# Eight K units moved one by one into the state-space groups, V into the last group's tail, V's transpositions in banks 4 and 5

## What was changed

Group g, from 1 on, takes K unit g - 1 between its first x unit and its z unit; K unit 7 stands behind the last group. The steps of the last group, which stood between K units, stand between the V units, and so do the `vt` steps. `vt` uses banks 4 and 5 alone; it waits for the T steps ahead of it in the order, and T waits for the `vt` adds ahead of it. `kadd` and `vadd` go to GpSimd's queue, at "keep" (ahead of the C units) and at "rows3" (end of group 0), and have a semaphore each. "rows6" stands in group 1. The tile `vx` lies elsewhere.

```diff
@@ list_units
     for g in range(GROUPS):
         add("B", g)
         add("x", (g, 0))
+        if g:
+            add("K", g - 1)
         add("z", g, width=GW)
         add("x", (g, 1))
-    for m in range(KT):
-        add("K", m)
+    add("K", KT - 1)
@@ make_schedule
-        unit("x", (g, 0), [second] + some(g - 1, ("T", g - 1, 0), ("T", g - 1, 1)) + [first] + some(g - 2, ("Y", g - 2)) + some(g - 3, ("YT", g - 3)))
+        unit("x", (g, 0), [second] + some(g - 1, ("T", g - 1, 0), ("T", g - 1, 1)) + [first] + some(g - 2, ("Y", g - 2)) + some(g - 3, ("YT", g - 3)) + [("rows6",)] * (g == 1))
+        if g:
+            unit("K", g - 1)
...
-    after_k = {0: [("conv2",) + late.pop(), ("S", b - 1), ("Sown", b - 1)], 1: [("T", b, 0), ("T", b, 1), ("Y", b - 1), ("YT", b - 2)],
-               2: [("T", b, 2), ("T", b, 3), ("Yr", b - 1)], 3: [("T", b, 4), ("L", b), ("Yn", b - 1)], 4: [("S", b), ("Sown", b)],
-               5: [("Y", b), ("YT", b - 1), ("Yr", b)], 6: [("Yn", b), ("rows6",)], 7: [("YT", b)]}
+    unit("K", KT - 1, [("conv2",) + late.pop(), ("S", b - 1), ("Sown", b - 1)])
+    after_v = {0: [("T", b, 0), ("T", b, 1), ("Y", b - 1), ("YT", b - 2)], 1: [("T", b, 2), ("T", b, 3), ("Yr", b - 1)],
+               2: [("vt", 0), ("T", b, 4), ("L", b), ("Yn", b - 1)], 3: [("S", b), ("Sown", b), ("vt", 1)],
+               4: [("Y", b), ("YT", b - 1), ("Yr", b), ("vt", 2)], 5: [("Yn", b), ("vt", 3)], 6: [("YT", b), ("vt", 4)],
+               7: [("vt", 5), ("vt", 6)]}
     for m in range(KT):
-        unit("K", m, after_k[m])
-    for m in range(KT):
-        unit("V", m, [("vt", m - 1)] if m else [])
+        unit("V", m, after_v[m])
     unit("q", 0, (), {0: [("vt", KT - 1)]})
@@ SyncE
-                if t == UNITS[AT["B", 2]].first:
-
-                    wait_region(sp)
-                    sp.dma_start(kT[:, :, :], kadd_d).then_inc(region_kv, 16)
-                    sp.dma_start(vt[:, :, :], vadd_d).then_inc(region_kv, 16)
@@ GpSimd, "keep" and "rows3"
                     pool.dma_start(lfx[32:48, :], lfadd_d).then_inc(region_in, 16)
+                    pool.dma_start(kT[:, :, :], kadd_d).then_inc(kadd_in, 16)
...
                     pool.dma_start(logf_d, steps_[32:48, :]).then_inc(logf_out, 16)
+                    pool.dma_start(vt[:, :, :], vadd_d).then_inc(vadd_in, 16)
@@ VectorE, "vt"
-                    dve.wait_ge(region_kv, 32)
-                    b, full_tiles = 4 + pair(m), len(VROWS) - 1
+                    dve.wait_ge(vadd_in, 16)
+                    b, full_tiles = 4, len(VROWS) - 1
@@ TensorE, "T" and "vt"
                     wait(pe, t_act, 5 * g + t - 1)
+                    wait(pe, v_added, VT_SO_FAR[step])
...
-                        pe.wait_ge(v_added, m - 1)
+                    pe.wait_ge(t_act, T_SO_FAR[step])
+                    pe.wait_ge(t_dve, T_SO_FAR[step])
+                    wait(pe, v_added, m)
                     for t, n in enumerate(VROWS):
-                        ins = turn(bank(4 + pair(m) + t // 4, P, n, at=t % 4 * P), vx[:, m % 2, t * P:t * P + n])
+                        ins = turn(bank(4 + t // 4, P, n, at=t % 4 * P), vx[:, m % 2, t * P:t * P + n])
```

More of the change, by code:

```diff
@@ L358, with count_turned @@
 SCHEDULE = make_schedule()
+def count_turned(kind, counted):
+    done, out = 0, {}
+    for step in SCHEDULE:
+        if step[0] == kind:
+            out[step] = done
+        done += step[0] == counted
+    return out
+VT_SO_FAR, T_SO_FAR = count_turned("T", "vt"), count_turned("vt", "T")
 def build_program(nc):
@@ L440, in build_program @@
             sqj = sb("sqj", [P, WIDE], F32, s)
-        with ExitStack() as s:
-            sb("past_z", [P, 6 * GW], F32, s)
-            vx = sb("vx", [P, 2, STREAM], F32, s)
         sb("past_ssd", [P, 19 * GW + 5 * P])
@@ L495, in build_program @@
                 cs = sb("cs", [48, KEYS], F32, e)
+            with ExitStack() as e:
+                sb("past_steps", [P, 6 * STREAM], F32, e)
+                vx = sb("vx", [P, 2, STREAM], F32, e)
             with ExitStack() as e:
@@ L558, in build_program @@
         hid_hi, hid_ready = sem("hid_hi"), sem("hid_ready")
-        htok_ready, region_in, region_kv = sem("htok_ready"), sem("region_in"), sem("region_kv")
+        htok_ready, region_in, kadd_in, vadd_in = sem("htok_ready"), sem("region_in"), sem("kadd_in"), sem("vadd_in")
         rows_act, rows_dve, rows_pe, logf_out, lfx_ready, ck_clear, ck_ready = sem("rows_act"), sem("rows_dve"), sem("rows_pe"), sem("logf_out"), sem("lfx_ready"), sem("ck_clear"), sem("ck_ready")
@@ L1102, in evac @@
                 elif kind == "K":
-                    dve.wait_ge(region_kv, 32)
+                    dve.wait_ge(kadd_in, 16)
                     k = in_halves(kT[:, u.n, 0:STREAM])
@@ L1108, in evac @@
                 elif kind == "V":
-                    dve.wait_ge(s_given, GROUPS)
                     wait(dve, v_turned, u.n - 1)
@@ L1594, in _ @@
                         pe.wait_ge(v_added, KT)
-                        pe.wait_ge(region_kv, 32)
                     if i % per == 0:
@@ L1611, in _ @@
                     wait_emptied(pe, AT["q", c])
-                    pe.wait_ge(v_added, KT)
+                    pe.wait_ge(y_used, GROUPS)
+                    pe.wait_ge(os_ready, GROUPS)
                     for j in range(4):
```

## The program it belongs to

```python
h = h + 0.5 * swiglu(rmsnorm(h), ffn1_w_in, ffn1_w_out)
u = rmsnorm(h)
z, xbc, dt_raw, q, k, v, f, g_ssm, g_attn = split(u @ w_in)
xbc, conv_state = causal_conv(xbc, conv_hist, conv_w, conv_b)      # silu of a 4-tap convolution
o_ssm = ssd_chunked(x, dt, a, B, C, ssm_init)                      # 32 heads, 8 groups, state 128
o_ssm = group_rmsnorm((o_ssm + d_skip * x) * silu(z)) * ssm_norm
k_all, v_all = concat(k_pre, k), concat(v_pre, v)                  # both are also outputs
o_attn = softmax(q @ k_all * scale + cq - ck, causal) @ v_all      # 16 heads, forget bias
h = h + (sigmoid(g_ssm) * (o_ssm @ w_br_ssm) + sigmoid(g_attn) * (o_attn @ w_br_attn)) @ w_out
h = h + 0.5 * swiglu(rmsnorm(h), ffn2_w_in, ffn2_w_out)
```

## Baseline

| what | value |
|---|---|
| time, median of 3 runs | 1019.31 us (1018.62 to 1020.55) |
| the profiled execution's own time, its span | 1018.52 us, 1016.6 us |
| spans of the cores | 1010.7 to 1016.7 us |
| granted TensorE clock, mean of each core | 0.981 to 0.990 |
| busy: PE, DVE, ACT, POOL | 946.8, 624.5, 461.1, 119.0 us |
| split of a whole tile, L1150 | x199, mean 1232 ns |
| transfer `kT<-kadd`, SyncE's queue | 2368 KB, 14.0 us from issue to landing |
| transfer `vt<-vadd`, SyncE's queue | 2560 KB, 21.5 us |
| groups, K units and V units in the slowest core | about 441 to 679, 728 and 777 us (start of the evacuations) |

### Profiler output for the unedited kernel

One profiled execution on the slowest core, in us unless ns is written; L12 is line 12 of the kernel. 1 busy time (PEld: TensorE's weight loads), 2 busy tenths in 40 slices (PEclk: granted clock), 3 DMA queues, 4 the chain that ended last, 5 costly groups with the idle time before them and its releaser, 6 DMA issues. The chain is left out here.

```text
span 1016.6 us, 17188 instructions; the slowest of 8 cores (1010.7 to 1016.7 us)
## 1 busy us (share of the span) xinstructions
PE 946.8 (93%) x6981; PEld 850.0 (84%) x6981; DVE 624.5 (61%) x883; ACT 461.1 (45%) x744; POOL 119.0 (12%) x114
## 2 busy tenths in 40 slices
PE   4999999999999999787999989999999899999995
PEld 3999999999999999677998889899997555655672
DVE  5634334443434436668787887784645766789984
ACT  4322222222222224644566555563313665778874
POOL 3111011100110012202223312331100000000000
PEclk9999999999999999998999999999999999999998
DMA  6422422243223312456633323332434649699992
GB/s 207 125 70 77 125 86 86 63 119 104 73 76 103 93 53 86 137 166 201 213 94 115 99 65 112 111 113 91 87 102 141 226 148 328 199 336 326 336 322 99
DMA packets 40915, 145.26 MB, mean 143 GB/s; under 512 B 5088, under 2 KB 5360, under 8 KB 40580
## 3 DMA queue, kind: packets, MB, share of 16 engines
q1 hardware_dynamic: 39636, 140.89, 43.5%
q0 software_dynamic: 1200, 3.27, 1.2%
HBM read 141.96 MB, written 2.17 MB: 142 GB/s over the span
## 5 line engine op out<-in xcount | busy, mean ns | idle before, releaser
L1400 PE MATMUL ps<-xh,wh 128*128 128x264 f32 (+1 forms) x1360 | 282.9, 289 | 22.7 <-DVE xl L1156 15.9
L1150 DVE TENSOR_TENSOR wl<-raw,wh 128x1024 fp32r<-128x1024 f32 (+2 forms) x199 | 243.1, 1232 | 90.7 <-ACT wh L857 89.6
L1400 PE MATMUL ps<-xh,wl 128*128 128x264 f32 (+1 forms) x1360 | 279.5, 287 | 0.0
L1400 PE MATMUL ps<-xl,wh 128*128 128x264 f32 (+1 forms) x1360 | 278.6, 286 | 0.0
L857 ACT ACTIVATE wh<-raw 128x1024 fp32r<-128x1024 f32 (+2 forms) x199 | 199.0, 1008 | 149.5 <-PE ps L1400 129.8
L1400 PEld LDWEIGHTS ps<-xh,wh 128*128 128x128 f32 (+1 forms) x1360 | 213.5, 190 | 25.5 <-issue 12.5
L1400 PEld LDWEIGHTS ps<-xh,wl 128*128 128x128 f32 (+1 forms) x1360 | 212.9, 190 | 0.0
L1400 PEld LDWEIGHTS ps<-xl,wh 128*128 128x128 f32 (+1 forms) x1360 | 212.4, 190 | 0.0
L1150 DVE TENSOR_TENSOR wl<-rawx,wh 128x1024 fp32r<-128x1024 f32 x64 | 77.1, 1230 | 10.8 <-ACT wh L857 10.1
L1241 DVE SCALAR_TENSOR_TENSOR cvt<-xp,parh,cvt 128x528 f32<-128x528 f32 (+1 forms) x96 | 62.5, 651 | 29.8 <-ACT cvt L939 27.6
L1400 PE MATMUL ps<-hh,wh 128*128 128x264 f32 x352 | 72.0, 286 | 2.2 <-DVE h L1090 2.0
(11 more groups left out here) (252 smaller groups left out, 1259.2 us busy)
## 6 DMA issues: line engine op xcount, KB each, us to landing
raw<-w SPq DMA_DIRECT2D x167, 512.0 KB, 4.2
rawx<-w SPq DMA_DIRECT2D x64, 512.0 KB, 9.4
raw<-w SPq DMA_DIRECT2D x24, 384.0 KB, 3.0
vt<-vadd SPq DMA_DIRECT2D x1, 2560.0 KB, 21.5
kT<-kadd SPq DMA_DIRECT2D x1, 2368.0 KB, 14.0
h<-x SPq DMA_DIRECT2D x4, 528.0 KB, 10.4
raw<-w SPq DMA_DIRECT2D x8, 256.0 KB, 2.5
sini_s<-sini POOLq DMA_DIRECT2D x8, 128.0 KB, 3.1
```

Of the source, the lines that this page charges most:

```text
L1150: dve.tensor_tensor(wl[:, t % SLOTS, 0:n], src, wh[:, t % SLOTS, 0:n].bitcast(F32), ALU.subtract).then_inc(rest_dve, 1)
L1400: ins = pe.matmul(bank(pair(i) + a, HALF, mrows), w[:, s, k * P:k * P + mrows], x[:, k, a * HALF:(a + 1) * HALF], start=k == 0 and w is wh ...
```

## Timing with the edit

Change in run time: +1.5%.

The kernel after took 1035.76 us (median of 4 runs, 1031.98 to 1038.61), the kernel before 1019.93 us (4 runs): a ratio of 1.0152, 95% interval 1.0116 to 1.0189. It is slower by 15.8 us, where 6.5 us faster was forecast. The profiled execution took 1038.61 us, with a span of 1036.7 us on core 4. Over the 32 core spans of its four runs the mean is 1028.7 us; the kernel before has 1014.5 us on cores of like clock (see the table of the experiments).

A forecast was written before the change was run, and what follows sets the result against it. The prediction took VectorE's lateness to bound the state-space groups, while the V stretch had TensorE full. Its sum was 1019.3 - 11 (xdd waits) + 3.5 (tail) + 1 (kadd) = 1012.8 us, range 1008 to 1018.

The forecast's parts named there:

- VectorE's lateness bounds the state-space groups: State-space groups: TensorE is short of work because VectorE reaches xdd late; transpositions waited 13.3 us, 11 times.
- Of these 13.3 us 11 are gained: State-space groups: each K unit lets VectorE catch up by about 3.1 us, so 11 us of xdd waits go.
- The rival named in the prediction: Groups: VectorE's order, not load, delays xdd; waits shrink to 8, tail and opening cost 6 and 4: 1024 us; slower 0.10.
- The tail costs 3.5 us: V units: transpositions serialize with VectorE's adds on banks 4 and 5; with lesser waits around T, L, S, 3.5 us lost.
- The two waits for V's adds: After V units 2 and 7: T(7,4) behind vt 0, vt 6 behind vt 5, about 1.2 us each.
- The kadd transfer costs 1 us: C units: the 2368 KB transfer lands while they fetch weights, already served just in time; 1 us lost.

The follow-up runs named there:

- the six kernels: Six follow-up kernels, each the kernel after with one thing or three things moved, run beside the kernel before; medians 1021.71 to 1033.87 us.

## Looking back

### Why the prediction was wrong

**VectorE's lateness bounds the state-space groups: right in part.** Before, TensorE waited there 13.3 us, in eleven waits, for xdd, VectorE's step that empties the banks of a transposition. With the K units in the groups these waits vanished to the last one, as was forecast.

**Of these 13.3 us 11 are gained: wrong, and this is the step that failed.** The argument set sums of busy time against each other: a K unit gives TensorE 5.7 us and VectorE 2.6 us, so VectorE catches up by 3.1 us. It did not ask which unit must come next and how much time lies between K's last matmul and the next use of K's banks. Between them stands only z, 2.8 us of matmuls, and VectorE did the Y and YT steps and a split before K's evacuation. So the second x unit of a group waited for kT, the instruction that empties K's banks, seven times, 14.9 us in half of the cores and up to 16.8 in the others. From group 2 to the last x unit TensorE was idle for 13.1 us before and 13.4 us after. With Y and YT put behind the K unit, and nothing else changed, the same stretch has 3.1 us of idle TensorE, the mean span of cores of like clock fell from 1028.7 to 1014.3 us, and the ratio to the kernel before fell from 1.0152 to 1.0002. The main cause of the miss is so the order in which VectorE reaches K's banks: the groups cost 1.8 us, in the mean of eight cores, where they should have given 11, and with the order mended they gave 12.3. So what VectorE's load was said to allow did come, once the order let it. The rival named in the prediction, that order and not load holds VectorE's results back, was right in kind; it named xdd, and the wait was kT's. This cause alone does not make the kernel slower than before: with all K units behind the groups, and the rest of the change kept, the mean span was 1026.7 us against 1014.5 before. The other parts of the change, below, cost that much.

**The tail costs 3.5 us: in kind right, too small.** The two waits for V's adds came just where they were placed, T(7,4) behind the transposition of V 0 and the transposition of V 6 behind that of V 5. TensorE's timeline, core 0 of the kernel after:

```profile
745.17 0.71 PE L1391 MATMUL ps<-consts_s,vx 128*128 128x128 f32 x5
747.63 0.38 PE L1391 MATMUL ps<-consts_s,cvx 128*74 128x128 f32 x2 [1.75 <-DVE vt L1372]
```

They were 1.75 us each, where 1.2 was worked out. In core 0, up to V unit 7 the tail took 3.1 us more than before and from there to the first scores 3.0 us more, 6.1 in all; 3.5 us of it is these two waits, and the rest is not told apart.

**The kadd transfer costs 1 us: mis-sized.** By the start of group 0 core 0 was 4.7 us late, and the mean of the eight cores 3.1 us. In core 0 ScalarE waited 8.33 us for a weight tile of the C units, 4.22 us before. With both transfers back on SyncE's queue, issued 16 us later, the wait was 4.49 us, and group 0 began 3.4 us earlier. The prediction had seen that the weights came just in time there, and still counted a 2368 KB transfer next to them as nearly free. The Trainium skill, "DMA: Bandwidth & Descriptors", section "Queues, rings and completion order", says that each DMA engine takes the queues it has work for in turn, packet by packet. By that rule a large transfer on another queue takes turns from the weights. The wait, nearly doubled, fits it, but no run here tells the other queue from the earlier time.

**Left out: rows6.** The diff moves the step rows6, 3.6 us of VectorE's work, from a place between the last K units into group 1. With it alone put behind K unit 7, group 1 was 3.3 us shorter in core 0, and the mean span 3.5 us. The prediction had no term for it.

In sum: -11 + 3.5 + 1 was forecast. Core 0 shows about 0 in groups 2 to 7, +3.3 for rows6, +6.1 in the tail, +5.5 up to group 1 and -0.4 at the end, 14.5 us. The parts outside the groups cost more than the groups should have given; with VectorE's order mended both about cancel, and that kernel is level with the kernel before (1014.3 and 1014.5 us). With the transfers and rows6 moved as well, cores with an undisturbed clock took 1007.7 us in the mean, 7.1 us less than the 1014.8 us of the kernel before, but the time of the slowest core, 1022.71 us against 1023.15, did not fall, as every execution had cores at a lowered clock.

### What to carry to other kernels

When work is moved to fill an engine's gaps, look not at the sums of busy time but at each buffer that the moved work takes: what must empty it, what stands ahead of that on the emptying engine, and how long the next user of the buffer is held off by work in between. A short unit right behind a long one is a poor cover, and moving other work behind the evacuation can be worth as much as the whole move. Price every line of the diff, also those that only make room: here a transfer and a 3.6 us step, cost about 8 us together (moved back one by one they gave 4.4 and 3.5 us of mean span).

### What the runs showed of the hardware

Cores of a die could run for 150 us and more at a granted clock of 0.81, which lies between the two levels of 1.2 and 2.4 GHz. In the kernel with Y, the transfers and rows6 moved, core 0 had it from 440 to 600 us (0.71 in one slice of 10 us) and went back to 1.00 after that, while core 5 of the same execution had 1.00 from 490 us on. In these kernels it cost more where TensorE was better fed. For the kernel before, with 13.1 us of idle TensorE from group 2 to the last x unit, the mean span of cores at a mean clock of about 0.96 was 5.0 us above that of the others (1019.8 and 1014.8), and for the kernel with the transfers alone moved back, with 13.3 us, it was 5.8 us above (1030.1 and 1024.3). For the two with Y behind K, with 3.1 us, it was 11.8 (1026.1 and 1014.3) and 11.4 us above (1019.1 and 1007.7). A gain in a stretch where TensorE is the limit can so be lost from the time of the slowest core, though each undisturbed core has it.

The Trainium skill, "TensorE: Matmul & The Clock Gate", section "Seeing it yourself", tells of a limiter that takes a whole die to 13/16 of the clock and holds it there while the load lasts. The level agrees, 0.81. The other two points agree only in part, and the measurement decides. In the profiled execution of the kernel with all three moves all four cores of die 0 had a mean clock of 0.960 to 0.962, and those of die 1 0.982 to 0.988. But in the executions of the six kernels and of the kernel before beside them, a die with cores under 0.975 had all four of them there 39 times, and only one pair (its first two or its last two cores) 42 times: in the profiled execution with the transfers alone moved back, core 2 had 0.81 from 510 to 590 us and core 0 of the same die 1.00. And the lowered clock ended near 600 us, though TensorE was busy for 98.74 of the next 100 us.
